# Hybrid attention and state-space decoder step on 8 cores: where the low halves of split weights are computed, the order of the out projection's halves, and a fifth buffer for high halves

## The diff under test

All low halves are computed by VectorE. That of x's first slot comes at the head of VectorE's part of `dt`; those of out slots 0 and 1 and the product `gain` move ahead of `att_v 2`, those of out slots 2 and 3 stand at the end of MIXERS. TensorE multiplies the second half of mix with out slots 0 and 1 before `mix 0`, and with slots 2 and 3 right ahead of their first half, after `mix 0`. GpSimd no longer subtracts; it starts the gathers when the first high half is written. In the tail the high halves go round five buffers and not four, the fifth being the place of vtk, which is free once the attention has used it.

```diff
 MIXERS = [
...
-    ("att_v", 2), ("y", 0), ("pv", 7), ("att_v", 3), ("gate", 0), ("pv", 8), ("squares", 0), ("pv", 9), ("o", 0), ("ssd", 0), ("mix", 1), ("split", 2),
-    ("norm", 0), ("split", 3), ("out_s", 0), ("mix", 0), ("low", 3), ("gain", 0), ("out_s", 1), ("out_s", 2), ("out_s", 3),
+    ("low", 0), ("low", 1), ("gain", 0), ("att_v", 2), ("y", 0), ("pv", 7), ("att_v", 3), ("gate", 0), ("pv", 8), ("squares", 0), ("pv", 9), ("o", 0),
+    ("ssd", 0), ("mix", 1), ("split", 2), ("norm", 0), ("split", 3), ("out_s", 0), ("out_s", 1), ("mix", 0), ("low", 2), ("low", 3),
 ]
...
-HIGH = [0, 1, 4] + [s % 2 for s in range(LATE - 3)] + [(1, 0, 2, 3)[e % 4] for e in range(len(WIDE) - LATE)]
+HIGH = [0, 1, 4] + [s % 2 for s in range(LATE - 3)] + [(1, 0, 2, 3, 5)[e % 5] for e in range(len(WIDE) - LATE)]
...
-BY_POOL = [FIRST[i] for i in (("x", 0), ("out", 1), ("out", 2), ("up", 0), ("up", 1))]
...
+            elif HIGH[s] == 5:
+                act.wait_ge(S("att_v"), H)
...
-            arrived(pool, FIRST["x", 0])
-            split_low(pool, nc.gpsimd, FIRST["x", 0])
+            pool.wait_ge(S("w_high"), 1)
             for g in range(2 * GROUPS):
...
-            for n in BY_POOL[1:]:
-                split_low(pool, nc.gpsimd, n)
             pool.wait_ge(S("state_ready"), 2)
...
                     pe.wait_ge(S("m_low"), 1)
-                    if n == 3:
-                        turned(pe, ("pv", GROUPS))
                     out_half(n, 1)
 
             pe.wait_ge(S("m_low"), 2)
             for k in range(4):
                 s = FIRST["out", k]
+                if k == 3:
+                    turned(pe, ("pv", GROUPS))
+                if k >= 2:
+                    out_half(k, 1)
                 out_half(k, 0).then_inc(used_sem[PLACE[s]], 1)
...
                 elif kind == "dt":
 
+                    split_low(v, FIRST["x", 0])
                     v.wait_ge(S("sums_ps"), 1)
...
-                elif item in (("split", 0), ("low", 3)):
-                    split_low(v, nc.vector, FIRST["out", n])
+                elif kind == "low":
+                    split_low(v, FIRST["out", n])
...
                     for s in next_slots(item):
-                        if s not in BY_POOL:
-                            split_low(v, nc.vector, s)
+                        split_low(v, s)
```

More of the change, by code:

```diff
@@ L305, in high_of @@
             place = (high[:, 0, :], high[:, 1, :], pages_r[:, 0, :], pages_r[:, 1, :],
-                     at_r(A_SC, SLOT))[HIGH[s]]
+                     at_r(A_SC, SLOT), vtk_r[:, :])[HIGH[s]]
             return place, max((WIDE[i] for i in range(s) if HIGH[i] == HIGH[s]), default=None)
@@ L321, in lowered, with split_low @@
         def lowered(n):
-            mine = [i for i in WIDE if (i in BY_POOL) == (n in BY_POOL)]
-            return S("w_low_pool" if n in BY_POOL else "w_low"), mine.index(n) + 1
-        def split_low(eng, unit, n):
+            return S("w_low"), WIDE.index(n) + 1
+        def split_low(v, n):
             s = WIDE.index(n)
-            eng.wait_ge(S("w_high"), s + 1)
-            unit.tensor_tensor(slot_r(n), slot(n), high_of(s)[0], ALU.subtract).then_inc(lowered(n)[0], 1)
+            v.wait_ge(S("w_high"), s + 1)
+            nc.vector.tensor_tensor(slot_r(n), slot(n), high_of(s)[0], ALU.subtract).then_inc(S("w_low"), 1)
         def next_slots(item):
```

## The program it belongs to

```python
h = _rmsnorm(x, g_mix) * (1 + sc1) + sh1
proj = h @ w_in
q, k, v, z, xbc, dt_raw = jnp.split(proj, SPLITS, axis=-1)
...
o = attend(q, k, v)
att = _diff_combine(o, _diff_lambda(lq1, lk1, lq2, lk2, lam_init), subln_g, lam_init)
xbc_act, conv_state = _causal_conv(xbc, conv_prefix, conv_w, conv_b)
ssd, h_T = _ssd_branch(xbc_act, z, dt_raw, h0, dt_bias, a_log, d_skip, ssd_norm_g, chunk)
mix = jnp.concatenate([att, ssd], axis=-1).astype(x.dtype) @ w_out
x = x + ga1 * mix
h2 = _rmsnorm(x, g_ffn) * (1 + sc2) + sh2
u = jax.nn.relu(h2 @ w_up)
x = x + ga2 * ((u * u) @ w_down)
```

## Where the time went without the edit

| what | value |
|---|---|
| time, median of 3 runs | 397.19 us (396.44 to 397.51) |
| time of the profiled execution | 399.38 us |
| span of its slowest core (core 5) | 397.8 us (the cores: 389.4 to 397.8) |
| TensorE matmul busy | 336.3 us (85%) |
| VectorE busy | 231.3 us (58%) |
| ScalarE busy | 176.7 us (44%) |
| GpSimd busy | 101.6 us (26%) |
| low halves on VectorE, high half in `high_r` (L329, x19) | mean 2481 ns of one |
| low halves on GpSimd, high half in `high_r` (L329, x3) | mean 4625 ns of one |
| high halves on ScalarE (L319, x22) | mean 1905 ns of one |
| share of the chain that ended last | PE 60%, DVE 14%, DMA 11%, issue 7%, ACT 4%, POOL 2% |

### Its profile

How to read it: one execution, slowest core, us unless ns; L and a number is a source line. 1 busy time by engine, 2 the same in 40 slices (tenths; PEclk the granted TensorE clock), 3 DMA queues, 4 the chain that set the end, 5 groups by cost and what they waited for, 6 DMA issues and landing times.

```text
span 397.8 us, 7559 instructions; the slowest of 8 cores (389.4 to 397.8 us)
## 1 busy us (share of the span) xinstructions
PE 336.3 (85%) x2862; PEld 274.1 (69%) x2862; DVE 231.3 (58%) x335; ACT 176.7 (44%) x239; POOL 101.6 (26%) x91
## 2 busy tenths in 40 slices
PE   1866788989995999999999599749539999999993
PEld 0723466867773766679886476439429999999992
DVE  2036564878777243154224413874969877869872
ACT  1413145515467233135522225241346789785741
POOL 1000485004464305350234335340901000000000
PEclk9975789999998799999999857957758999999997
DMA  7999999887989996996437943530914999999900
GB/s 173 315 330 349 310 333 257 310 302 234 331 261 302 316 339 218 320 309 255 143 111 223 257 130 91 179 154 5 367 52 126 358 320 339 343 344 332 405 30 30
DMA packets 18582, 98.49 MB, mean 248 GB/s; under 512 B 3735, under 2 KB 3996, under 8 KB 9076
## 3 DMA queue, kind: packets, MB, share of 16 engines
q1 hardware_dynamic: 12708, 79.98, 60.0%
q0 software_dynamic: 5840, 18.04, 14.7%
HBM read 96.87 MB, written 1.14 MB: 246 GB/s over the span
## 4 chain that ended last, share of the span: by engine, by line
PE 60%; DVE 14%; DMA 11%; issue 7%; ACT 4%; POOL 2%; SPq 1%; DVEq 1%; ACTq 0%; POOLq 0%
PE bank L546 27%; PE bank L538 8%; PE bank L539 8%; DMA ring<-in_weights 5%; PE bank L482 4%; DMA pages<-in_pages_k,idx 3%; DMA pages<-in_pages_v,idx 3%; ACT arena L828 2%; POOL pages L448 2%; DVE ring_r L329 2%; PE bank L656 2%; PE bank L567 2%; DVE arena L1392 2%; PE bank L745 1%; DVE arena L1408 1%
## 5 line engine op out<-in xcount | busy, mean ns | idle before, releaser
L546 PE MATMUL bank<-high_r,arena_r 128*72 128x256 f32 (+1 forms) x352 | 67.3, 293 | 2.6 <-DVE arena_r L1138 2.6
L546 PE MATMUL bank<-ring_r,arena_r 128*72 128x256 f32 (+1 forms) x216 | 62.7, 290 | 0.0
L538 PE MATMUL bank<-arena_r,high_r 128*128 128x260 f32 x224 | 59.7, 288 | 1.8 <-DVE ring_r L329 1.8
L539 PE MATMUL bank<-arena_r,high_r 128*128 128x260 f32 x224 | 58.4, 282 | 0.8 <-issue 0.8
L329 DVE TENSOR_TENSOR ring_r<-ring,high_r 128x2048 fp32r<-128x2048 f32 x19 | 47.0, 2481 | 15.8 <-ACT high_r L319 15.8
L448 POOL DMA_INDIRECT pages<-in_pages_k,idx x32 | 36.9, 1154 | 65.4 <-PE bank L656 58.5
L546 PE MATMUL bank<-pages_r,arena_r 128*72 128x256 f32 x288 | 52.0, 282 | 0.0
L319 ACT ACTIVATE high_r<-ring 128x2048 fp32r<-128x2048 f32 x22 | 41.7, 1905 | 21.7 <-PE bank L546 15.4
L546 PEld LDWEIGHTS bank<-high_r,arena_r 128*72 128x72 f32 (+1 forms) x352 | 48.0, 150 | 4.3 <-issue 4.3
L828 ACT ACTIVATE arena<-bank 128x260 f32<-128x260 f32 (+8 forms) x54 | 23.9, 474 | 58.1 <-PE bank L539 27.0
L538 PEld LDWEIGHTS bank<-arena_r,high_r 128*128 128x128 f32 x224 | 42.2, 188 | 7.8 <-issue 7.7
(11 more groups left out here) (257 smaller groups left out, 572.1 us busy)
## 6 DMA issues: line engine op xcount, KB each, us to landing
ring<-in_weights SPq DMA_DIRECT2D x56, 1024.0 KB
arena<-in_weights SPq DMA_DIRECT2D x12, 1024.0 KB, 10.1
vtk<-in_weights SPq DMA_DIRECT2D x4, 1024.0 KB
arena<-in_x_feat SPq DMA_DIRECT2D x2, 1040.0 KB, 9.4
arena<-in_gains SPq DMA_DIRECT2D x2, 288.0 KB
pages<-in_pages_k,idx POOLq DMA_INDIRECT x32
pages<-in_pages_v,idx POOLq DMA_INDIRECT x32
near<-bias_table POOLq DMA_DIRECT2D x2, 192.0 KB, 7.1
```

The lines of the kernel that those rows point to most:

```text
L538: mm(b0[0:m, 0:HF], w_[:, f, c0:c0 + m], x[:, f, 0:HF], start=st, stop=en)
L539: ins = mm(b1[0:m, 0:HF], w_[:, f, c0:c0 + m], x[:, f, HF:T], start=st, stop=en)
L546: ins = mm(out, x_[:, f, m0:m0 + m], w_[:, j, :], start=start and j == 0 and k == 0, stop=stop and j == len(fs) - 1 and k == 2)
```

## Expected

Bound by a chain of small VectorE operations and the matmuls between, through stretches where GpSimd subtracts. 9.4 us at the sums plus perhaps 1 us early, less a little for the tail: about 10 off 397.2, so 387.2 us (383.5 to 391.5).

## On the chip

The kernel now needs 3.0% less time.

The changed kernel took 387.7 us (median of 4 runs, 383.7 to 395.2), the kernel before 396.81 us beside it (4 runs, 396.1 to 397.5). This median, and that of 391.9 us for the changed kernel once more further on, include executions in which the cores of one die had a lower granted clock, and every ratio given here is taken without those. The ratio is 0.9704, 95% interval 0.9637 to 0.9772, which is 11.7 us less (9.0 to 14.4). That is clearly faster.

A forecast was written before the change was run, and what follows sets the result against it.

The forecast's parts named there:

- The stalls: VectorE operations beside GpSimd's subtractions: about 2.7 us removed at the four multiplications, 3.8 at L1392, 4.1 at L1408.
- VectorE's queue takes back a part of the gain: Before the first sums into x: four subtractions, 9.1 us from about 269; second half starts 9.4 us earlier.
- TensorE's order: Between mix and first sums into x: 24 matmuls left of 60, TensorE through out slots 0 and 1 some 5 us earlier.
- The early stage: At the operation on g (L1107): up to 2.2 us removed, perhaps 1 us kept; weight stream may take the rest.
- The tail: After the sums into x: a little taken off the gain because DMA is nearly full there; no size given.
- That it would come out slower, at 400 us: Four serial subtractions and an earlier gather rush starve TensorE, tail gives nothing back: 400 us; chance of slower 0.04.

## Looking back

### Why the prediction was right, and where it was off

The prediction was 387.2 us, about 10 us less; measured were 387.7 us as median and 11.7 us less by the ratio (9.0 to 14.4). The main cause of the outcome is that VectorE no longer stands still while GpSimd subtracts. With the change kept (with four buffers for high halves, 389.9 us) and three subtractions put on GpSimd whose result nobody reads, the stretch from the gate of the state-space branch to the second half of the first sums into x took 34.5 us and not 26.4, and the time came to 396.3 us, 0.9971 of the kernel before (0.9916 to 1.0026): as good as the whole gain was gone. But moving the subtractions is not enough for the whole gain. With them moved and nothing else changed the kernel took 391.8 us, 0.9875 of the kernel before (0.9828 to 0.9921), 5.0 us of the 11.7: in TensorE's old order VectorE's longer queue waits for buffers that TensorE still reads, and this takes the other part back.

1. *The stalls.* Forecast: 2.7 us at the four multiplications of the attention rows, 3.8 us at a sum into x, 4.1 us at the product behind it. Measured: 3.89 to 1.14 us, 4.26 to 0.42 us, 4.80 to 0.70 us. Right. From the first half of the sums to the second it took 10.9 us before and 2.9 after, with the subtractions moved alone as well.

2. *VectorE's queue takes back a part of the gain.* Forecast: four subtractions in a row from about 269 us, the second half of the sums 9.4 us earlier. Measured in the slowest core: the queue from 265.3 us, on a time base that was by then 3.2 us earlier, and 9.5 us. It adds up: 2.7 and 8.0 us of stalls are gone, the queue of 8.8 us is 0.7 longer than VectorE's wait for TensorE's matmuls was (8.1), and it starts 0.5 late for a reason told in 3. The mechanism was right, and that the size is met to the tenth is in part luck: with the forecast's own numbers (sums from 278 and not 278.8, 3.8 and 4.1 us of stalls gone) the second half starts near 281.0 and not 280.3, 8.7 us earlier. The queue began 0.5 us sooner than forecast and took 8.8 us and not 9.1, which made that good.

3. *TensorE's order.* The prediction had TensorE some 5 us earlier through out slots 0 and 1 and took that lead as used up by VectorE's queue. That missed what the order does. With the old order put back alone the stretch from the gate grew by 2.7 us, since the high half of an up slot goes into out slot 0's buffer and waits until TensorE is through with that slot (ScalarE waited 6.4 us); with four buffers as well it grew by 4.9 us. The sum still came out, as it was worked out for the new order, where neither wait binds. But the credit goes elsewhere than the prediction put it. From the copy ahead of the gate, a start that is the same work in both kernels, 9.5 us were gained; moving the subtractions alone gave 4.6, and the order with the fifth buffer the other 4.9. With the new order the fifth buffer is worth nothing in this stretch (26.4 us with four and with five); with the old one it is worth 2.2 us. The new order also has a small price that the prediction left out: TensorE is still at out slots 0 and 1 when the last part of mix is ready, so VectorE waited 1.7 to 2.1 us for the transposes and not 1.5.

4. *The early stage* is the term that was sized too small, as far as it can be followed. Forecast: the operation on g loses its 2.2 us stall, and about 1 us is kept. Measured: the stretch from g to x's first sums fell by 2.2 us, from 16.9 to 14.7 (median of the cores). With that subtraction alone back on GpSimd it was 16.3 us. But x's first low half did not fall into time that VectorE has, which the prediction had said it would: TensorE waited 1.1 us for it at 56.0 us, where before it had waited 2.4 us for VectorE's stalled work. The 2.2 and the 9.5 us add up to the 11.7 measured. Still, how much of the 2.2 reaches the end can't be read, as the next 180 to 190 us vary by more.

5. *The tail.* A little was taken off because DMA is nearly full there. It lost nothing: from the second half of the sums to the end 108.2 us before and 107.9 after, and TensorE has no gap. Windows of the changed kernel, core 7 (TensorE's busy us, granted clock, DMA share, GB/s):

```profile
284.00:336.00 52.00, 51.87 (x444) 0.97 0.87 288
336.00:378.00 42.00, 42.00 (x358) 1.00 0.71 258
```

That it would come out slower, at 400 us, by TensorE starving behind four subtractions in series and an earlier rush of gathers, did not happen. The queue did stand in front of the sums, for 8.8 us, but the stalls that were gone were longer than what it added. The gathers began at 45.3 us and not 49.7 (slowest cores), and TensorE's waits for streamed weights were 2.1 us in the whole execution, 1.9 before.

### What to carry to other kernels

Before work is moved to an idle GpSimd, look at what VectorE does in those microseconds: an elementwise instruction there can hold a chain of short VectorE operations for its whole length, and the profile books the standing as VectorE's busy time. A mean that is larger than the usual duration of the same form is the mark of it: 2481 ns before, 2291 ns after. A queue in program order couples things that share no data: with the subtractions moved but TensorE's old order kept, the sums into x waited for the low half of a later weight, that for its high half, and that for a buffer TensorE still read. So price an order, a buffer and an engine together: the fifth buffer was worth 2.2 us in one order and nothing in the other. And start the clock of a stretch at work that the change does not move: from the gate the gain read 10.4 us, from the copy ahead of the moved work 9.5.

### What the runs showed of the hardware

Which VectorE instructions are held, and that either engine can be the one that waits. Timeline of the kernel before, core 5, VectorE and GpSimd:

```profile
247.21 4.53 POOL L329 TENSOR_TENSOR ring_r<-ring,high_r 128x2048 fp32r<-128x2048 f32 x1
...
247.94 5.96 DVE L329 TENSOR_TENSOR ring_r<-ring,high_r 128x2048 fp32r<-128x2048 f32 x1
...
279.66 0.41 DVE L1391 TENSOR_TENSOR arena<-bank,modbc 72x256 f32<-72x256 f32 x1
```

and of core 0 of the same execution:

```profile
239.91 2.27 DVE L329 TENSOR_TENSOR ring_r<-ring,high_r 128x2048 fp32r<-128x2048 f32 x1
...
240.31 6.28 POOL L329 TENSOR_TENSOR ring_r<-ring,high_r 128x2048 fp32r<-128x2048 f32 x1
...
244.44 2.70 DVE L1341 TENSOR_TENSOR arena<-arena 72x512 f32<-72x512 f32 x1
```

In core 5 GpSimd began first, at 247.21, and VectorE's subtraction took 5.96 us; in core 0 VectorE began first and kept its 2.27 us, and GpSimd's took 6.28. The sum of L1341, with both inputs in SBUF, came beside its end and took 2.70 us and not 0.69. The sum of L1391, with one input in PSUM (bank), took its usual 0.41 us at 279.66, inside GpSimd's subtraction that began at 279.36. So did the one at 280.70 us, beside the second of two GpSimd instructions, in the kernel with the three unread subtractions on GpSimd. The operation on g, with one SBUF input of 8 values in each partition, took up to 3.76 us beside a subtraction on GpSimd, and 0.17 without. The Trainium skill, page "SBUF — State Buffer", section "Who interferes with whom", states this as an exclusive hold of the shared port pair: an instruction of VectorE with two SBUF inputs contends with one of GpSimd that reads SBUF, `tensor_scalar` can contend in its two-port modes, and whoever issues first keeps it for the whole instruction. The traces agree with all three. By the Trainium skill, page "GPSIMD Engine Reference", section "Elementwise — side-by-side cycle accounting", a `tensor_tensor` add of 2048 float32 values takes GpSimd 4497 ns and VectorE 2293 ns. The trace agrees: 4.53 and 2.29 us for subtractions that nothing held.

When both have work queued, the two alternate. In the kernel with the unread subtractions two GpSimd instructions in a row, 3.6 us each when free, took 11.25 to 11.26 us in all eight cores: VectorE had begun one subtraction just before them and got one more between them.

TensorE's clock came back sooner, and the first sums did not wait for it. Windows of the kernel before, core 5, and then of the changed kernel, core 7 (busy time and count of TensorE; in the second, of TensorE's matmuls and weight loads, VectorE, ScalarE and GpSimd; then granted clock, DMA share, GB/s):

```profile
269.00:273.60 4.60, 4.58 (x24) 0.50 0.00 0
273.60:279.00 5.40, 5.40 (x47) 0.99 0.18 15
```

```profile
256.00:264.00 8.00, 5.80 (x31) 5.60 (x31) 4.15 (x11) 4.56 (x5) 0.00 (x0) 0.57 0.37 154
264.00:269.00 5.00, 3.68 (x34) 3.56 (x33) 4.06 (x3) 3.87 (x3) 0.00 (x0) 1.00 0.16 20
```

Before, the granted clock was at half (1.2 GHz) from 260 to 273.6 us. In that time TensorE paused for 4 us for the held multiplications and then multiplied without a gap from 269.7. In the changed kernel the multiplications took 1.14 us and TensorE had out slot 1 to multiply meanwhile: it was busy from 259 to 264 us without a gap and had the full clock (2.4 GHz) from 264. The first sums then waited for VectorE's queue, not for TensorE. No run shows what the clock alone was worth.
